# Moving the early output-projection items of a hybrid decoder step behind the last attention unit

**Profiler page.** One profiled execution on the slowest core, in us unless ns is written; L12 is line 12 of the kernel. 1 busy time (PEld: TensorE's weight loads), 2 busy tenths in 40 slices (PEclk: granted clock), 3 DMA queues, 4 the chain that ended last, 5 costly groups with the idle time before them and its releaser, 6 DMA issues.

```text
span 995.0 us, 21234 instructions
## 1 busy us (share of the span) xinstructions
PE 948.0 (95%) x8950; PEld 807.3 (81%) x8950; DVE 449.5 (45%) x809; ACT 382.7 (38%) x637; POOL 31.0 (3%) x61
## 2 busy tenths in 40 slices
PE   4999999989999898899898999999999999999998
PEld 4998999989977576666556899998777899987776
DVE  6544575737658645743836624321131333321312
ACT  5235436213232666754425425442111244431110
POOL 0000001114200000000000000000000000000000
PEclk9999999999999998999799999999999999999999
DMA  8212112311202595589957022221212432202222
GB/s 253 65 64 66 64 64 100 101 51 50 78 3 90 203 329 180 189 271 318 381 199 264 1 86 85 86 85 34 68 69 84 142 113 85 78 9 85 85 85 96
DMA packets 63849, 118.33 MB, mean 119 GB/s; under 512 B 5182, under 2 KB 33438, under 8 KB 63754
## 3 DMA queue, kind: packets, MB, share of 16 engines
q1 hardware_dynamic: 60938, 111.68, 33.2%
q0 software_dynamic: 2816, 5.29, 1.6%
HBM read 110.41 MB, written 6.54 MB: 118 GB/s over the span
## 4 chain that ended last, share of the span: by engine, by line
PE 87%; DVE 6%; ACT 3%; issue 2%; DMA 2%; SPq 0%; DVEq 0%; ACTq 0%
PE PS L803 18%; PE PS L804 17%; PE PS L805 17%; PE PS L960 7%; PE PS L1122 3%; PE PS L1390 3%; PE PS L1192 2%; PE PS L1144 2%; PE PS L831 2%; PE PS L1109 2%; PE PS L1083 2%; PE PS L1228 1%; PE PS L1100 1%; PE PS L1329 1%; PE PS L1332 1%
## 5 line engine op out<-in xcount | busy, mean ns | idle before, releaser
L2409 DVE TENSOR_TENSOR WL<-Wraw,WH 128x2048 fp32r<-128x2048 f32 x30 | 68.8, 2293 | 163.4 <-ACT WH L1722 163.4
L803 PE MATMUL PS<-h2H,WH 128*128 128x288 f32 x448 | 132.8, 296 | 0.0
L804 PE MATMUL PS<-h2L,WH 128*128 128x288 f32 x448 | 132.2, 295 | 0.0
L805 PE MATMUL PS<-h2H,WL 128*128 128x288 f32 x448 | 131.7, 294 | 0.0
L1722 ACT ACTIVATE WH<-Wraw 128x2048 fp32r<-128x2048 f32 x30 | 57.2, 1908 | 163.5 <-DMA Wraw<-in_w_mlp_down 140.9
L803 PE MATMUL PS<-WH,uH 128*128 128x512 f32 x256 | 101.4, 396 | 1.8 <-issue 1.8
L804 PE MATMUL PS<-WL,uH 128*128 128x512 f32 x256 | 99.8, 390 | 0.0
L805 PE MATMUL PS<-WH,uL 128*128 128x512 f32 x256 | 99.6, 389 | 0.0
L803 PEld LDWEIGHTS PS<-h2H,WH 128*128 128x128 f32 x448 | 83.9, 187 | 0.6 <-issue 0.6
L805 PEld LDWEIGHTS PS<-h2H,WL 128*128 128x128 f32 x448 | 84.4, 188 | 0.0
L804 PEld LDWEIGHTS PS<-h2L,WH 128*128 128x128 f32 x448 | 84.1, 188 | 0.0
(11 more groups left out here) (367 smaller groups left out, 1743.5 us busy)
## 6 DMA issues: line engine op xcount, KB each, us to landing
AR<-in_cache_kv SPq DMA_DIRECT2D x120, 384.0 KB, 4.7
Wraw<-in_w_mlp_down SPq DMA_DIRECT2D x16, 1024.0 KB, 5.0
Wraw<-in_w_mlp_up SPq DMA_DIRECT2D x14, 1024.0 KB, 5.5
W<-in_w_in SPq DMA_DIRECT2D x6, 1536.0 KB, 6.5
QK<-in_cache_kv SPq DMA_DIRECT2D x8, 384.0 KB, 5.8
AR<-in_x_prompt SPq DMA_DIRECT2D x4, 512.0 KB, 5.8
Wraw<-in_w_out SPq DMA_DIRECT2D x2, 1024.0 KB, 6.3
VQ<-in_x_prompt SPq DMA_DIRECT2D x4, 512.0 KB, 6.3
```

The source lines that it names most:

```text
L803: mm(out, lH, rH, start=start, stop=False, skip_group_check=skip)
L804: mm(out, lH, rL, start=False, stop=False, skip_group_check=skip)
L805: return mm(out, lL, rH, start=False, stop=stop, skip_group_check=skip)
L2409: tt(mlp_place(WL, q), mlp_place(Wraw, q), mlp_place(WH, q).bitcast(F32), SUB).then_inc(w_lo, 1)
```

**Old kernel.**

| | before |
|---|---|
| time, median of 3 runs (lowest to highest) | 997.18 us (996.65 to 998.47) |
| the profiled execution: its time, its span | 996.75 us, 995.0 us |
| TensorE busy | 948.0 us (95%) |
| VectorE busy | 449.5 us (45%) |
| ScalarE busy | 382.7 us (38%) |
| chain that ended last, TensorE's share | 87% |
| memory traffic over the span | 118 GB/s |

**Reference program.**

```python
def decoder_layer(x, shift0, s0, kv_past, logf_past, lw):
    h = rms_norm(x, lw['attn_norm'])
    proj = h @ lw['w_in']
    ...
    y_att = jnp.concatenate([y_fox, y_moba, y_sb], axis=2).reshape(b, t, H_ATT * HEAD_DIM)
    mix = jnp.concatenate([y_rwkv, y_att.astype(y_rwkv.dtype)], axis=-1)
    x = x + mix @ lw['w_out']
    h2 = rms_norm(x, lw['mlp_norm'])
    x = x + jnp.square(jax.nn.relu(h2 @ lw['w_mlp_up'])) @ lw['w_mlp_down']
    ...
```

**Patch.** All four On items move to later places in `PLAN`; nothing else moves against anything else.

```diff
-            K43 K44 Ay21 V5 K45 As22 K46 V6 K47 Ap22 V7 N1 Ay22 As23 S1 V8 Ap23 Ay23 V9 As24 P1 Ap24 O0 M1 Ay24 As25
-            X3 Ap25 Q1 X4 O1 X5 F0 Ay25 O2 T0 V10 O3 V11 V12 V13 V14 V15 V16 V17 V18 V19 F1 T1
+            K43 K44 Ay21 V5 K45 As22 K46 V6 K47 Ap22 V7 N1 Ay22 As23 S1 V8 Ap23 Ay23 V9 As24 P1 Ap24 M1 Ay24 As25
+            X3 Ap25 Q1 X4 X5 F0 Ay25 T0 O0 O1 O2 V10 O3 V11 V12 V13 V14 V15 V16 V17 V18 V19 F1 T1
```

**Outcome.** Slower: a run takes 0.95% more time than it did.

| | before | after |
|---|---|---|
| time, median (lowest to highest), 4 runs each | 997.83 us (996.65 to 999.42) | 1008.08 us (1005.34 to 1008.25) |
| ratio to before, 95% interval | | 1.0095 (1.0072 to 1.0117) |
| the profiled execution: its time, its span | 996.75 us, 995.0 us | 1005.34 us, 1003.5 us |
| TensorE busy | 948.0 us | 948.9 us |

A forecast was written before the change was run, and what follows sets the result against it. The prediction took TensorE to set the end where the change acts: 997.2 us plus 8.0 us for the later items plus 2 us for the clock gives 1007.2 us, range 1004.4 to 1010.2; slower had chance 0.94.

The forecast's parts named there:

- The limit: Around unit 23, TensorE sets the end; V10, O3 and page values behind have no wait to absorb the 8.0 us.
- the forecast of a bare wait: Without the moved items TensorE idles about 2.7 us before unit 23 is turned and 4.5 us before T0.
- T0's new start: T0 follows ScalarE's scaling of the result, starting near 501.7 us instead of 504.28, 2.6 us sooner.
- The sum: Behind T0, three items add about 10.6 us, less 2.6 us gained: V10 and O3 are reached 8.0 us later.
- Say 2: Extra time from low clock, in part over the moved items: 2 us, within 0.5 to 3.5 us.
- one more stretch of low clock: TensorE's new idle stretches, as long as an earlier 2.57 us one, bring another stretch with the clock at 0.50.

**Why the prediction was right.**

**The main cause.** The order, not the amount of work, made the kernel slower. Three items of TensorE work (O0, O1 and O2), 10.3 us at full clock, ran before in TensorE's waits for the other engines. Moved behind T0, they bring T0 forward by only 2.3 us, counted from the end of the block choice on VectorE, and add their own time after it. From the end of the block choice to V11's first turning on TensorE the kernel took 14.6 us before and 24.6 us after: 10.0 us more, and the medians differ by 10.3 us. With throw-away products put into the two waits that the change left bare, this stretch was still 7.9 of the 10.0 us longer than in the kernel before; this 7.9 us is the order's part. The other 2.1 us, which these products gave back in the profiled execution, is the clock: granted at 0.50 until 504.6 us, over T0 and the first moved items, where the kernel before had it at 1.00 from about 490.4 us on. This split into 7.9 and 2.1 us is read from one profiled execution.

**The limit.** The prediction held that TensorE sets the end there, with the items themselves on the chain, and that nothing behind them takes the loss up. That held from T0 on: the three items are 11.59 us of the chain after, and behind V11's first turning the profiled executions took 486.46 and 486.23 us, before and after. The 10.0 us lost in 25 us of the timeline are as much as the medians lost (10.3 us). Ahead of T0 the chain after lies on VectorE and ScalarE, with one turning of TensorE between, as the forecast of a bare wait implies.

**T0's new start.** It was put at 501.7 us, right behind ScalarE's scaling, with VectorE's block choice as the first link of the chain. T0 did follow the scaling directly, and the copy of unit 22's result did follow the block choice. The stretch from the block choice to T0 shrank from 10.2 to 7.9 us, so T0 gained 2.3 us where 2.6 were forecast (2.5 us, if T0's start before is taken from the chain, 504.28 us, as the prediction did).

**The sum.** 10.6 us of items less 2.6 us was forecast as 8.0 us; with throw-away products in the bare waits the stretch was 7.9 us longer than before. Moving O0 alone behind T0, with throw-away products of the same size in its old place, cost 3.3 us in the profile and 3.0 us in the median (999.42 against 996.40 us): one item of 3.44 us, as the sum has it. The whole forecast, 1007.2 us, was 0.9 us under the measured 1008.08. Its range, 1004.4 to 1010.2 us, is wider by 1.3 us below and 1.5 us above than its terms give (997.2 + 8.0 + 0.5 to 3.5, so 1005.7 to 1008.7), without a reason given; the measured time lies in both.

**The clock.** "Say 2", within 0.5 to 3.5 us, was forecast, and 2.1 us came. How it would come was wrong in part, so the closeness of the two numbers is partly luck. The prediction spoke of one more stretch of low clock, set off by the new waits. In the profile of the change no new one began: the one that had begun ahead of the change (at 480.6 us there) went on to 504.6 us, as no item was there that kept TensorE at work. In two other executions a new one did begin, from a clock at 1.00: with O0 in its old place and O1 and O2 behind T0, in the bare wait of 4.36 us; and with all three items moved but T0 behind them, at 491.0 us, just ahead of the bare wait for the block choice. So which of the two happens differs by kernel or by execution, and the prediction's way is possible too. The bare waits were also shorter than forecast (1.7 and 3.0 us, not 2.7 and 4.5), since the attention products ahead of them ran at half clock and took up a part of the waits. Where these products ran at full clock, the first wait was 3.16 us (T0 behind the three items) and the second 4.36 us (O1 and O2 behind T0).

The Trainium skill, "TensorE: Matmul & The Clock Gate", Part 1, says that the throttled state is the default and that activity releases it; the clock has the two levels 1.2 and 2.4 GHz. The traces agree: with O0 behind T0 and throw-away products in its old place, which kept TensorE at work from 481.6 to 492.8 us, the clock went from 0.50 to 1.00 at about 488.4 us, and with that place empty it stayed at 0.50 to about 501 us. The same page, under "Terms", puts the penalty at the throttled time times (1 - K/N). In the kernel after, the clock was low from the end of the block choice to 504.6 us, 11.9 us, which by that rule is an estimate of 6 us. Measured were 2.1 us, in one profiled execution. TensorE was idle for a third of this time (7.94 of 11.93 us busy), and the part of its work ahead of T0 ran while ScalarE's chain set T0's start.

**What stays open.** The 2 us of the clock are seen in the profiled execution with throw-away products in the two bare waits, but not in the median of that kernel (1007.41 against 1007.78 us without them). The one comparison of medians that bears on it is O0 alone behind T0, without and with its old place filled: 6.1 and 3.0 us above the kernel before. With O1 and O2 behind T0 and O0 in its old place, three of six runs took 1006.5 to 1007.5 us, 5.3 to 6.3 us more than the profiled one (1001.21 us); why is not known.

**What to carry to other kernels.**

Work of the limiting engine that runs in its waits for others costs little where it stands (here 10.3 us of it held T0 back by 2.3 us); gathered behind the last wait it costs its whole time, less what the chain in front of that wait moves forward. Price such a move by the start of the next step that really waits for another engine, not by busy times, which here differed by 0.9 us of 10. And look at what the gaps do to the clock: a wait left bare can make the real work beside it slower, so that filling it even with work that is thrown away can pay. It did in O0's old place by 3.1 us of the medians, and by 0.4 us, less than the runs can tell, in the two bare waits of the change. Neither filled kernel was as fast as the order before.

**What the runs showed of the hardware.**

- Added work made a kernel faster: with O0 behind T0, 3.8 us of throw-away products in its old place brought the loss to the kernel before from 6.1 to 3.0 us (1003.24 against 997.17, 999.42 against 996.40 us), and O1 behind them took 3.60 us at full clock instead of 5.67 us.
- The low clock cost 2.1 us with all three items behind T0 and 2.2 us with O0 alone there, each against the same order with throw-away products (one profiled execution of each). Worked out against sums of full-clock durations it was 2.6 us with O1 and O2 behind T0 and 2.8 us with T0 behind the items.
- The block choice ended between 491.6 and 495.2 us in eight profiled executions of kernels that differ only in TensorE items which that point doesn't wait for; two executions of the same changed kernel had 492.6 and 495.2. The granted clock ahead of that point differed too: at 0.50 from about 473.3 to 476.7 us before, at 1.00 in the first profile of after. It fell to 0.50 between 480.6 and 484.5 us in six of the eight, behind a pause of TensorE of 2.57 to 3.29 us; in the other two, with pauses of 2.33 and 1.21 us there, it stayed at 1.00 until 491.0 and 497.9 us. A difference of 2 us between two spans says little until it is placed on the timeline.
